# Six ring slots for the gate weights, and expert matrices loaded from the attention units on

## What was changed

- The gate and later loads of the attention half (`n >= L_MG`) go around slots 2 to 7. Slots 0 and 1 take expert loads 0 and 1 once the MLA products have read them. A pair of gate loads is issued when the products of the pair three before it are made; it was four before.
- Expert load 2 goes to slot 16 after the compressed outputs; loads 3, 4 and 5 go to the places of the MLA operands once eight units have used them; 6, 8, 9 and 10 follow at the end of the units.
- The branch output weights come one step later, each pair with the products of gate pairs 3, 4 and 5 (before: 2, 3, 4). The first two `w_out` loads wait for the first branch's products, the other two for the second's (before: the end of gate pair 5, and the first branch).
- Small tiles are moved so that those places are free, and `PERM` is rewritten to match. The number of loads that come before load 23 is the same, and so are `moe_sync` and the arithmetic.

```diff
-PERM = [8, 9, 10, 11, 12, 13, 14, 15, 16, 17, 19, 0, 1, 2, 3, 18, 4, 5, 6, 7]
+PERM = [0, 1, 16, 8, 9, 10, 11, 12, 13, 14, 19, 18, 15, 6, 7, 17, 4, 5, 2, 3]
...
-    nqT = region(5120, 4, T)
+    nqT = region(9728, 4, T)
...
-    bias0 = region(9728, H, P)
+    bias0 = region(5120, H, P)
...
-    left1 = region(16384, T)
+    left1 = region(14592, T)
...
-        return region(21504 + 1024 * p, NT, 2 * T) if p < 3 else region(18432 + 1024 * (p - 3), NT, 2 * T)
+        return region((22528, 23552, 21504, 20480, 18432, 19456)[p], NT, 2 * T)
...
     def att_slot(n):
-        return (4 + n) % RING
+        return (4 + n) % RING if n < L_MG else 2 + (n - L_MG) % (RING - 2)
...
-    fifth = (region(16896, 512), region(17408, 512), region(16896, 512))
-    fifth_third = region(17920, 512)
+    fifth = (region(14848, 512), region(15872, 512), region(14848, 512))
+    fifth_third = region(15360, 512)
...
-            for n in range(RING, ATT_LOADS):
-                m = n - RING
-                if m < L_UQ:
-                    sp.wait_ge(s_proj, m + 1)
-                elif m == L_UQ:
-                    sp.wait_ge(s_mq, 4)
-                    sp.wait_ge(s_mk, 2)
-                elif m < L_WO:
-                    sp.wait_ge(s_gp, product(4, (m - L_MG) // 2))
-                else:
-                    sp.wait_ge(s_mg, made(4, 0))
+            for n in range(RING, L_MG + 6):
+                sp.wait_ge(s_proj, n - RING + 1)
                 attention_load(sp, layer, n)
...
+            sp.wait_ge(s_proj, JOBS)
+            sp.wait_ge(s_mq, 4)
+            sp.wait_ge(s_mk, 2)
+            for c in (0, 1):
+                moe_load(sp, layer, c)
+            sp.wait_ge(s_oc, 4)
+            moe_load(sp, layer, 2)
+
+            for p in range(PAIRS):
+                sp.wait_ge(s_gp, product(4, p))
+                for n in (L_MG + 2 * (p + 3), L_MG + 2 * (p + 3) + 1):
+                    attention_load(sp, layer, n)
...
-                if n == 27:
+                if p == 2:
 
                     sp.wait_ge(s_qk, 8)
-                    for c in (0, 1):
+                    for c in (3, 4):
                         moe_load(sp, layer, c)
-                if n == 33:
-
-                    sp.wait_ge(s_pv, UNITS)
-                    for c in (2, 3, 4, 5):
-                        moe_load(sp, layer, c)
-                    sp.wait_ge(s_oe, UNITS)
-                    sp.wait_ge(s_u, 2 * PAIRS)
-                    for c in (6, 8):
-                        moe_load(sp, layer, c)
-
-            sp.wait_ge(s_mg, made(6, 1))
-            sp.wait_ge(s_tp, weights_done(4, 1))
+                    sp.wait_ge(s_pv, 8)
+                    moe_load(sp, layer, 5)
+
+            sp.wait_ge(s_pv, UNITS)
+            for c in (6, 8, 9, 10):
+                moe_load(sp, layer, c)
+            sp.wait_ge(s_mg, made(4, 0))
+            for n in (L_OUT, L_OUT + 1):
+                attention_load(sp, layer, n)
+            sp.wait_ge(s_mgd, row_done(4, 0))
+            moe_load(sp, layer, 11)
+            sp.wait_ge(s_mg, made(4, 1))
+            for n in (L_OUT + 2, L_OUT + 3):
+                attention_load(sp, layer, n)
+            sp.wait_ge(s_mgd, row_done(4, 1))
             moe_load(sp, layer, 13)
-            sp.wait_ge(s_mg, made(4, 1))
-            moe_load(sp, layer, 12)
-            sp.wait_ge(s_mgd, row_done(4, 1))
-            moe_load(sp, layer, 11)
             sp.wait_ge(s_mg, made(6, 2))
             sp.wait_ge(s_tp, weights_done(4, 2))
             moe_load(sp, layer, 15)
             sp.wait_ge(s_mg, made(4, 2))
             moe_load(sp, layer, 14)
             sp.wait_ge(s_mgd, row_done(4, 2))
-            for c in (9, 10, 17):
+            for c in (12, 17):
                 moe_load(sp, layer, c)
             moe_load(sp, layer, SLOTS + 1)
             sp.wait_ge(s_tp, q_made(2, 3))
-            moe_load(sp, layer, 19)
+            moe_load(sp, layer, 16)
             sp.wait_ge(s_op, Q6)
             last_extra_row(sp, layer, 0)
             sp.wait_ge(s_tp, q_made(4, 3))
+            moe_load(sp, layer, 19)
+            sp.wait_ge(s_op, Q7)
+            moe_load(sp, layer, 18)
+            sp.wait_ge(s_op, Q4B)
             moe_load(sp, layer, 20)
-            sp.wait_ge(s_op, Q7)
-            moe_load(sp, layer, 16)
-            sp.wait_ge(s_op, Q4B)
-            moe_load(sp, layer, 18)
             last_extra_row(sp, layer, 1)
```

More of the change, by code:

```diff
@@ L1000, in attention_sync @@
                     sp.dma_start(bias8, cum_rows[layer].partition_broadcast(P)).then_inc(s_cb, 16)
-                if n == 23:
+            sp.wait_ge(s_proj, JOBS)
[9 more added lines that the diff above has]
+                    attention_load(sp, layer, n)
+                if p == 0:
                     sp.wait_ge(u_tb, 16)
@@ L1006, in attention_sync @@
                       .then_inc(s_bias, 16)
-                if n == 25:
+                if p == 1:
                     sp.wait_ge(u_ms, 3 + layer)
```

## What the kernel has to compute

```python
for l in range(DEPTH):                      # DEPTH = 2
    h = rmsnorm(x, norm_attn[l])
    proj = h @ w_in[l]                      # 1024 x 6336; the last 3072 columns are the merge logits
    ...
    gates = sigmoid(merge_logits + b_merge[l]).reshape(B, T, 3, D)
    mixed = (gates[:, :, 0] * (out_a @ w_o_nsa[l]) + gates[:, :, 1] * (out_b @ w_o_mla[l])
             + gates[:, :, 2] * (out_c @ w_o_fox[l]))
    x = x + mixed @ w_out[l]
    x = x + hier_moe(rmsnorm(x, norm_ffn[l]), ..., moe_w_gate[l], moe_w_up[l], moe_w_down[l])
return rmsnorm(x, norm_final)
# hier_moe: 2 experts of one group of 8 per token, 32 experts, each with gate and up (1024 x 256)
# and down (256 x 1024): 96 matrices of 1 MB in a layer
```

## The kernel as it stood

| | |
|---|---|
| median of 3 runs | 1005.36 us |
| profiled execution, time and span | 1003.93 us, 1002.2 us |
| TensorE busy, matmul | 923.2 us (92%) |
| VectorE, ScalarE, GpSimd busy | 439.1, 253.1, 80.8 us |
| HBM read | 291.50 MB, 294 GB/s over the span |
| issue to landing, `w_out` and `moe_w_down` of 1 MB | 7.9 and 14.6 us |

### Profiler output for the unedited kernel

One profiled execution on the slowest core, in us unless ns is written; L12 is line 12 of the kernel. 1 busy time (PEld: TensorE's weight loads), 2 busy tenths in 40 slices (PEclk: granted clock), 3 DMA queues, 4 the chain that ended last, 5 costly groups with the idle time before them and its releaser, 6 DMA issues. The chain is left out here.

```text
span 1002.2 us, 14463 instructions
## 1 busy us (share of the span) xinstructions
PE 923.2 (92%) x5660; PEld 616.0 (61%) x5660; DVE 439.1 (44%) x1092; ACT 253.1 (25%) x716; POOL 80.8 (8%) x122
## 2 busy tenths in 40 slices
PE   9999999999999998677899999999999999986675
PEld 8999778775455643334289987878744655532241
DVE  2654686774773211111145447677468621210012
ACT  2212454552111020000121125565411202010002
POOL 0300010104000000000031000000310000000000
PEclk9999999999999999898999999999999999997898
DMA  9966765439989999999997273447398899999994
GB/s 279 288 204 206 205 158 143 168 100 319 337 344 373 420 421 421 421 421 422 361 333 242 85 252 106 137 107 247 124 368 336 312 422 420 422 421 420 421 414 180
DMA packets 133211, 295.13 MB, mean 294 GB/s; under 512 B 14142, under 2 KB 93076, under 8 KB 111636
## 3 DMA queue, kind: packets, MB, share of 16 engines
q1 hardware_dynamic: 128832, 289.41, 77.9%
q10 hardware_dynamic: 4308, 4.75, 2.3%
HBM read 291.50 MB, written 2.64 MB: 294 GB/s over the span
## 5 line engine op out<-in xcount | busy, mean ns | idle before, releaser
L1376 PE MATMUL bank<-ring,tail 128*128 128x256 f32 x672 | 156.3, 384 | 0.5 <-ACT bank L1650 0.5
L2437 PE MATMUL bank<-ring,tail 128*32 128x512 f32 x896 | 112.7, 661 | 46.7 <-DMA ring<-in_moe_w_up 42.6
L1376 PEld LDWEIGHTS bank<-ring,tail 128*128 128x128 f32 x672 | 124.3, 190 | 24.7 <-issue 8.5
L2437 PEld LDWEIGHTS bank<-ring,tail 128*32 128x32 f32 x896 | 32.9, 120 | 122.4 <-issue 122.1
L2783 DVE SCALAR_TENSOR_TENSOR tail<-tail,bank 128x256 f32<-128x256 f32 x16 | 6.7, 421 | 230.9 <-ACT tail L2595 230.9
L1245 PE MATMUL bank<-tail,ring 128*128 128x128 f32 x672 | 77.3, 276 | 1.2 <-DVE ring L1884 1.2
L1245 PEld LDWEIGHTS bank<-tail,ring 128*128 128x128 f32 x672 | 76.4, 192 | 2.2 <-DVE ring L1884 1.4
L1737 ACT ACTIVATE ring<-ring,small 128x128 f32<-128x128 f32 (+1 forms) x128 | 56.6, 444 | 74.0 <-DVE small L2067 74.0
L1538 PE MATMUL bank<-ring,tail 128*128 128x512 f32 x168 | 73.6, 593 | 0.0
L2494 PE MATMUL bank<-ring,tail 128*32 128x512 f32 x480 | 60.1, 609 | 6.2 <-DVE tail L2796 3.6
L2444 PE MATMUL bank<-tail 128*128 128x512 f32 x128 | 59.2, 605 | 0.0
(11 more groups left out here) (347 smaller groups left out, 1303.4 us busy)
## 6 DMA issues: line engine op xcount, KB each, us to landing
ring<-in_moe_w_up SPq DMA_DIRECT2D x56, 1024.0 KB, 21.8
ring<-in_moe_w_gate SPq DMA_DIRECT2D x56, 1024.0 KB, 19.8
ring<-in_moe_w_down SPq DMA_DIRECT2D x52, 1024.0 KB, 14.6
ring<-in_w_in SPq DMA_DIRECT2D x47, 1024.0 KB, 8.5
ring<-in_w_out SPq DMA_DIRECT2D x8, 1024.0 KB, 7.9
ring<-in_moe_w_down SPq DMA_DIRECT2D x16, 512.0 KB, 16.7
ring<-in_moe_w_gate SPq DMA_DIRECT2D x14, 512.0 KB, 9.1
ring<-in_moe_w_up SPq DMA_DIRECT2D x14, 512.0 KB, 9.1
```

Source lines behind the costliest of these rows:

```text
L1376: last = pe.matmul(dst, tokens[:, k, :], weights[:, k, :], start=False, stop=(k == KD // 2 - 1), skip_group_check=True)
L2437: last = pe.matmul(bank[4][CAP * e:CAP * e + CAP, :].rearrange("p (a f) -> p a f", a=2), XT[:, k, CAP * e:CAP * e + CAP], ring[:, lo:hi + ...
```

## Forecast, written ahead of the run

TensorE sets the pace up to the first expert products, then the DMA, full at 421 GB/s. The sum, 1005.4 + 0 to 2 us, less a little for smoother traffic, gave 1005 us, range 1001 to 1009.

## Measured

The kernel needs nearly the same time, 0.42% more.

The changed kernel takes 1008.27 us (median of 6 runs, 1007.7 to 1011.16), the kernel before, beside it, 1003.97 us (median of 6, 1002.38 to 1007.4). The ratio is 1.0042, 95% interval 1.003 to 1.0055: slower by about 4.3 us. Run again later beside 23 runs of the kernel before (1004.55 us), it took 1006.55 us (median of 12), ratio 1.0020 (1.0009 to 1.0031). So the change costs about 2 to 4 us.

What follows compares the result with a forecast made beforehand.

Steps and rivals of the forecast that it cites:

- the price of the late branch weights: Branch outputs: `w_o_fox` lands at about 230.9 us, first token sum at 234.0, just when TensorE needs it; 0 to 1 us per layer.
- The other way that I had named: Branch outputs: later branch and `w_out` weights arrive late at several products, 2 to 3 us per layer, about 1010 us; slower: 0.20.
- the expert half gives nothing back: From load 23 on: same event, same bytes, so of TensorE's 42.6 us wait for expert matrices about nothing comes back.
- 0 us, perhaps 1 us: Expert loads 16, 18, 19 and 20 keep their late places in another order: 0 us, perhaps 1 us either way.
- moving expert loads under the units gains nothing: Expert loads move from behind the attention units to under them; about nothing gained, as the queue before load 23 waits for places.

## Review

### Why the prediction was wrong

I forecast no difference (1005 us, most likely within 0.3%) and the kernel became slower, by 0.42% in the first comparison (1003.97 to 1008.27 us) and by 0.20% in a second (1004.55 to 1006.55 us). The range of 1001 to 1009 held 1008.27 us only because it was wide, and the 0.20% lie within 0.3% again, but neither makes the working right. By the traces of both comparisons the stretch of layer 0 from the first branch output to expert load 23 lost 2.0 to 2.2 us to the later weights, twice the most that I had allowed a layer. One step of the working failed.

**The main cause.** The output weights of the attention branches are issued one gate pair later. GpSimd takes differences of these weights in program order, so its last one (third branch, 2.35 us) moved from 234.54 us to 239.41 us in layer 0. There its start is 0.47 us ahead of VectorE's first difference of the first branch's weights. VectorE's operation, which has to end before the sixth branch product, took 2.96 us in place of 1.23, and TensorE waited 1.34 us for the result. From the first branch output to expert load 23 layer 0 lost 2.02 us; in layer 1, where VectorE came first by 0.11 us, only 0.34 us. With one wait that keeps GpSimd's difference behind VectorE's three, the changed kernel took 1004.41 us, ratio to the kernel before 1.0000 (0.9988 to 1.0013), and the stretch fell back to 77.02 and 76.67 us (before 76.59 and 76.68). With nothing changed but this overlap, put into the kernel before in both layers, it took 1008.4 us, ratio 1.0036 (1.0024 to 1.0047), and the stretch was 1.77 and 1.78 us longer. With the branch weights issued late in the kernel before (and expert loads 0 and 1 behind them), it took 1007.79 us, ratio 1.0024 (1.0012 to 1.0036). An overlap alone is not enough: with GpSimd's difference 0.05 us behind VectorE's first in place of ahead of it, the kernel before took 1004.81 us, ratio 1.0004 (0.9993 to 1.0016).

**The step that failed: the price of the late branch weights, "0 to 1 us per layer".** It was 2.02 us in layer 0 and 0.34 in layer 1, where I had 0 to 2 us for both. I followed `w_o_fox`, the second branch's weights, from its issue to GpSimd's first token sum and compared that with TensorE's need. That part was nearly right: I had the landing at 230.9, the difference done at 233.2 and the sum at 234.0; the trace has the difference from 231.33 to 233.68 and the sum until 234.37, and it cost 0.43 us in layer 0. But I stopped at the first consumer. GpSimd's list goes on: seven more sums, then the difference of `w_o_nsa`, the third branch's, whose weights were also 9 us later: GpSimd came to it at 239.4 us in layer 0, and in layer 1 it waited 0.64 us more for them to land. No wait for that difference itself shows. It did harm by where it fell, and I had no term for what two engines cost each other when they work at once. The row to look at was VectorE's at 239.37 us in the timeline before, beside GpSimd's next operations. The other way that I had named, weights late at several products for 2 to 3 us a layer, had about the right size in layer 0 but not the mechanism: one product waited for a late sum (0.43 us), and the rest came from the overlap.

**Right: the expert half gives nothing back.** The forecast was that the 42.6 us in which TensorE waits for expert matrices would stay, since the number of loads before load 23 is the same and the queue runs dry before it. It is 42.7 us after. Load 23 to the last gate and up products took 165.88 and 165.79 us before, 167.16 and 165.71 after. The extra 1.28 us did not come back in layer 0 of a second trace (165.50), but 167.39 came in layer 1 of it, and 166.63 in the one that took 1004.41 us, while four kernels with the old order (the one before and three tries on it) stayed between 165.45 and 166.25. My "0 us, perhaps 1 us" for the new order of the late loads is therefore neither confirmed nor refuted. (From load 23 on there are 73 matrices of the 96, not 72; nothing hangs on it.)

**Right, but for half of the reason: moving expert loads under the units gains nothing.** They gain nothing against the kernel before, but they are needed in the new order. With the loads moved back to the end of the units the changed kernel took 1020.61 us, ratio 1.0155, and TensorE waited 9.5 us for `w_out`, now behind ten expert loads. In the changed kernel TensorE has no wait for `w_out`. The later `w_out`, which was part of my way to the other side, did no harm there because those loads had gone ahead.

**What stays open.** The 2.4 us of the two stretches are 0.24%, and the two comparisons gave 0.42% (0.30 to 0.55) and 0.20% (0.09 to 0.31). Part of the gap may lie in the base: the six runs beside the first comparison had a median of 1003.97 us, the larger sets 1004.67 and 1004.55. A second, smaller cost that comes and goes is possible in two places. One is the stretch after load 23, above. The other is in layer 0, where ScalarE waits for a row of gate biases that its own DMA queue loads behind the store of the bias table. It waits for it in every kernel, 3.66 to 4.36 us in the four kernels with the old order, 4.74, 5.71 and 6.28 us in the three traces with expert loads under way at that time, and 3.51 us with these loads moved to the end of the units. In the second trace of the changed kernel TensorE's wait behind it was 2.65 us and its granted clock fell after it to 0.77 (mean of 5 us): against the first trace (2.09 us, clock 1.00) 0.56 us went to the longer wait and 1.57 us to slower products. From the MLA value products to the first branch output the changed kernel took 124.49 and 126.62 us in two traces and 123.51 with GpSimd's difference moved; those four kernels took 123.29 to 123.86, and with the early loads moved to the end of the units it was 122.29. No run took only this cost away in the kernel's own order, so its mean is not known; my estimate from these stretches is 0 to 3 us per execution.

### What to carry to other kernels

When a load comes later, follow the whole list of the engine that consumes it, not only the first result that somebody needs: everything behind it moves, and a long operation that nobody waits for can land on a short one that somebody does. Where VectorE and GpSimd each subtract two large tiles of on-chip memory at about the same time, as here, set their order with a wait, so that the one on the critical path never starts second; here one wait brought the time back to that of the kernel before, to within 0.13%. And before moving loads earlier, ask whether more of them come before the stretch in which the DMA is full: here their number stayed the same, and TensorE's wait in that stretch stayed at 42.7 us.

### What the runs showed of the hardware

The cost of an overlap depended on 0.35 us of timing. VectorE's operation of 1.23 us took 2.96 to 3.13 us when GpSimd's of 2.35 us had begun 0.30 to 0.47 us before it. When GpSimd began 0.05 to 0.22 us later than VectorE, VectorE's took 1.23 us, GpSimd's 3.21 to 3.38, and it was VectorE's next operation that took 3.25. Short operations shared the time as well: in layer 0 of the changed kernel GpSimd's sums right after its difference took 1.59 to 1.71 us each in place of 0.73, beside VectorE's second and third difference, which took 1.63 and 1.74 us.

A large load can also be slow to issue. In layer 0 of the changed kernel expert loads 0 to 2 are issued as six parts of 512 KB, and five of them held SyncE's queue for 3.9 to 9.7 us each, while ScalarE's queue was storing the 1.5 MB bias table, which only layer 0 does; the same parts in layer 1 took 0.37 to 0.51 us each to issue. That the store is the cause was not tested. The timeline of the changed kernel, layer 0 and then layer 1:

```profile
117.47 9.74 SPq L582 DMA_DIRECT2D ring<-in_moe_w_up  x1
127.25 3.91 SPq L582 DMA_DIRECT2D ring<-in_moe_w_gate  x1
...
607.52 0.51 SPq L582 DMA_DIRECT2D ring<-in_moe_w_up  x1
```

TensorE's granted clock fell at one place of the attention units in one of two traces of the same kernel. In the second trace of the changed kernel TensorE had waited 2.65 us for ScalarE at 142 us, and its mean granted clock was 0.77 at 140 to 145 us and 0.89 at 145 to 150, that is, it ran at the lower of its two levels (1.2 GHz in place of 2.4) for part of both. In the first trace, after a wait of 2.09 us at the same place, it stayed at 1.00. The stretches of the second one:

```profile
140.00:145.00 5.00, 2.77 (x15) 1.76 (x16) 2.63 (x5) 4.21 (x16) 2.15 (x2) 0.77 0.96 315
145.00:150.00 5.00, 5.00 (x23) 4.47 (x23) 1.79 (x11) 2.71 (x10) 0.00 (x0) 0.89 1.09 350
```
